# A bidirectional gated recurrence whose levels are built from short runs to long by gate products

**Profiler page.** One profiled execution on the slowest core, in us unless ns is written; L12 is line 12 of the kernel. 1 busy time (PEld: TensorE's weight loads), 2 busy tenths in 40 slices (PEclk: granted clock), 3 DMA queues, 4 the chain that ended last, 5 costly groups with the idle time before them and its releaser, 6 DMA issues.

```text
span 4003.4 us, 45224 instructions
## 1 busy us (share of the span) xinstructions
PE 3770.0 (94%) x16592; PEld 2950.0 (74%) x16592; DVE 1923.7 (48%) x2651; ACT 1364.1 (34%) x2086; POOL 256.1 (6%) x154
## 2 busy tenths in 40 slices
PE   6999699999999999999999988999998989799999
PEld 5888488878887777888566576788875667577887
DVE  7742677343335554332365567533336364854333
ACT  3222332232324553222433343323234334333221
POOL 2000200000000000000011001100001010120000
PEclk8999899999999999999999898999999989899999
DMA  7843288333332213333212131333331212123332
GB/s 269 268 120 97 68 260 270 105 90 98 96 96 70 62 48 90 99 91 98 81 38 70 27 81 41 88 96 98 95 99 52 57 35 71 40 74 89 99 91 88
DMA packets 639948, 390.85 MB, mean 98 GB/s; under 512 B 17856, under 2 KB 601408, under 8 KB 638656
## 3 DMA queue, kind: packets, MB, share of 16 engines
q1 hardware_dynamic: 634432, 376.82, 31.8%
q10 hardware_dynamic: 5376, 12.14, 0.9%
HBM read 386.81 MB, written 2.10 MB: 97 GB/s over the span
## 4 chain that ended last, share of the span: by engine, by line
PE 87%; DVE 7%; issue 2%; ACT 2%; POOL 1%; DMA 0%; ACTq 0%; DVEq 0%; POOLq 0%
PE bank L1950 24%; PE bank L1951 24%; PE bank L1952 24%; PE bank L2129 2%; PE bank L2090 1%; PE bank L1965 1%; DVE wb_lo L1398 1%; PE bank L1967 1%; PE bank L1966 1%; PE bank L2122 1%; DVE w_lo L1241 1%; POOL ssum L664 1%; PE bank L2260 1%; PE bank L1976 1%; PE bank L2071 1%
## 5 line engine op out<-in xcount | busy, mean ns | idle before, releaser
L1241 DVE TENSOR_TENSOR w_lo<-stage,w_hi 128x1024 fp32r<-128x1024 f32 x564 | 695.9, 1234 | 1436.5 <-ACT w_hi L727 1435.9
L1950 PE MATMUL bank<-h_hi,w_hi 128*128 128x512 f32 x3008 | 1207.3, 401 | 37.1 <-DVE h_lo L1497 27.3
L1951 PE MATMUL bank<-h_lo,w_hi 128*128 128x512 f32 x3008 | 1183.2, 393 | 0.0
L1952 PE MATMUL bank<-h_hi,w_lo 128*128 128x512 f32 x3008 | 1182.3, 393 | 0.0
L727 ACT ACTIVATE w_hi<-stage 128x1024 fp32r<-128x1024 f32 x564 | 596.6, 1058 | 1223.4 <-PE bank L1952 1215.4
L1950 PEld LDWEIGHTS bank<-h_hi,w_hi 128*128 128x128 f32 x3008 | 574.0, 191 | 175.3 <-DVE h_lo L1497 29.5
L1951 PEld LDWEIGHTS bank<-h_lo,w_hi 128*128 128x128 f32 x3008 | 573.3, 191 | 124.0 <-issue 8.1
L1952 PEld LDWEIGHTS bank<-h_hi,w_lo 128*128 128x128 f32 x3008 | 571.9, 190 | 122.5
L1952 PE MATMUL bank<-a_hi,w_lo 128*128 128x512 f32 x1056 | 410.8, 389 | 0.0
L1950 PE MATMUL bank<-a_hi,w_hi 128*128 128x512 f32 x1056 | 410.8, 389 | 0.0
L1951 PE MATMUL bank<-a_lo,w_hi 128*128 128x512 f32 x1056 | 410.8, 389 | 0.0
(11 more groups left out here) (270 smaller groups left out, 3854.3 us busy)
## 6 DMA issues: line engine op xcount, KB each, us to landing
stage<-in_ffn_w_in SPq DMA_DIRECT2D x176, 512.0 KB, 3.8
stage<-in_w_in SPq DMA_DIRECT2D x108, 512.0 KB, 3.9
stage<-in_w_gate_up SPq DMA_DIRECT2D x88, 512.0 KB, 3.7
ada_stage<-in_ada_w SPq DMA_DIRECT2D x128, 256.0 KB, 4.1
work<-in_ada_w SPq DMA_DIRECT2D x128, 256.0 KB, 5.5
stage<-in_ffn_w_out SPq DMA_DIRECT2D x64, 512.0 KB, 3.5
stage<-in_w_down SPq DMA_DIRECT2D x32, 512.0 KB, 3.7
stage<-in_ffn_w_out SPq DMA_DIRECT2D x32, 384.0 KB, 3.1
```

The costliest lines, as they stand in the source:

```text
L1241: nc.vector.tensor_tensor(lo, stage[:, slot * WORDS:(slot + 1) * WORDS], hi.bitcast(F32), ALU.subtract).then_inc(w_lo_ready, 1)
L1950: nc.tensor.matmul(dst, wh, chunk(hi, k), start=first and a == 0, stop=False)
L1951: nc.tensor.matmul(dst, wh, chunk(lo, k), start=False, stop=False)
L1952: ins = nc.tensor.matmul(dst, wl, chunk(hi, k), start=False, stop=last and a == len(ks) - 1)
```

**Starting point.**

| | before |
|---|---|
| device time, median of 3 (lowest to highest) | 4005.09 us (4004.41 to 4006.65) |
| the profiled execution | 4005.21 us, span 4003.4 us |
| busy: TensorE, VectorE, ScalarE, GpSimd | 3770.0 (94%), 1923.7 (48%), 1364.1 (34%), 256.1 (6%) us |
| the chain of work that ended last | TensorE 87%, VectorE 7%, issue 2%, ScalarE 2%, GpSimd 1% |
| idle of TensorE just before the score matmuls (L2221) | 60.2 us |
| mean granted TensorE clock | 0.964 |

**Task.**

```python
def forget(z, lb):
    f = lb + (1.0 - lb) * sigmoid(z)
    return 1.0 - f, log(f)                      # keys, log of the gate
k_f, lf_f = forget(f_fwd_in, lb_fwd)
k_b, lf_b = forget(f_bwd_in, lb_bwd)
# per head, with cum = cumsum(log_f) along the tokens:
#   scores[t, s] = sum_k q[t,k] * exp(cum[t,k] - cum[s,k]) * key[s,k]   for s <= t
#   o[t] = sum_s scores[t, s] * v[s]
o_fwd = hgrn2_chunk_scan(q, k_f, v, lf_f)
o_bwd = flip(hgrn2_chunk_scan(flip(q), flip(k_b), flip(v), flip(lf_b)))
o = rmsnorm(o_fwd + o_bwd, g_on) * sigmoid(g_in)
```

**Change tried.** Levels run the other way, from 0 over 1 to 256. Keys and queries are kept in place in `H_K` and `H_B` (queries already multiplied by one gate); to go from run length h to 2h, four half-width products per level multiply half of them with the product of the gates of the neighbouring run (`h_totals`, made once per layer ahead of the passes by pairwise products). Logarithms, running sums, arguments and exponentials are gone. For runs under 128 ScalarE copies the two halves of the keys into one tile; the six shortest levels go through the masked copy of VectorE, and ScalarE copies the other four. On TensorE every level is followed by a piece of a filler (two of the eight chunks of a gate projection, 6 matmuls, or the branch projection), so that a pass has two fillers in pieces and one whole at its end. Cut to its core (long removed blocks, which stand in the functions above, are left out):

```diff
+        LEVELS = [0, 1, 2, 4, 8, 16, 32, 64, 128, 256]
+        MASKED = 6
         def hv(ap, h):
             return ap.rearrange("p (n t h) -> p n t h", t=2, h=h)
...
+        def h_totals(i, h):
+            if h == 1:
+                return wk(H_F + i)
+            first = H_T * S + 4 * (S - 2 * (S // h))
+            return work[:, first + i * (S // h):first + (i + 1) * (S // h)]
+        def h_all_totals(h):
+            if h == 1:
+                return wk(H_F, 4)
+            first = H_T * S + 4 * (S - 2 * (S // h))
+            return work[:, first:first + 4 * (S // h)]
+        def h_halves(first, h, rows, c):
+            start, width = first * S + c * P, 2 * S + h
+            ap = work[rows, start:start + 2 * width].rearrange("p (t w) -> p t w", t=2)[:, :, 0:P]
+            ap = ap.rearrange("p t (n k) -> p t n k", k=2 * h)[:, :, :, 0:h]
+            return ap.rearrange("p t n h -> p n t h")
+        def h_turns(e):
+            return wk(H_I + e % 2)
+        def h_keys(p, e, c, rows):
+            h = LEVELS[e]
+            if not h:
+                return wk(H_SUM + p)[rows, c * P:(c + 1) * P]
+            if h >= P:
+                return wk(H_K + p + (2 if c * P // h % 2 else 0))[rows, c * P:(c + 1) * P]
+            return h_turns(e)[rows, c * P:(c + 1) * P]
+        def h_queries(p, e, c, rows):
+            h = LEVELS[e]
+            if not h:
+                return wk(H_Q + p)[rows, c * P:(c + 1) * P]
+            if h >= P:
+                run = c * P // h
+                return wk(H_B + p + (0 if run % 2 else 2))[rows, (run ^ 1) * h:((run ^ 1) + 1) * h]
+            return h_halves(H_B + p, h, rows, c)
...
+        def h_own(p, hp):
+            return h_scores(p, hp)[:, 0:4 * (S + P)].rearrange("p (b w) -> p b w", w=S + P)[:, :, 0:P]
+        def h_bank(e, hp, c):
+            if e == 9:
                 return bank[2 * hp + c // 2][:, (c % 2) * 256:(c % 2) * 256 + 256]
+            return bank[2 * (e % 3) + hp][:, c * P:(c + 1) * P]
...
+            def recurrence(p):
+                base = n.level // len(LEVELS)
+                f = H_PASS[p]
+                def keys(e):
+                    if e == 1:
+                        act.wait_ge(hinit_ready, 5 * (base // 2) + 1)
+                    else:
+                        act.wait_ge(hfac_ready, H_UPDATES * base + 4 * (e - 2) + 2)
+                    if n.level + e >= 2:
+                        act.wait_ge(hscored, 2 * (n.level + e - 1) if e >= 2 else 2 * n.level)
+                    for half in range(2):
+                        nc.scalar.activation(hv(h_turns(e), LEVELS[e])[:, :, half],
+                                             hv(wk(H_K + 2 * half + p), LEVELS[e])[:, :, half], ACT.Copy)                             .then_inc(hkeys_ready, 1)
+                for e in range(1, MASKED):
+                    keys(e)
+                fill(f)
+                keys(MASKED)
+                keys(MASKED + 1)
+                for e in range(MASKED, len(LEVELS)):
+                    h = LEVELS[e]
+                    if e == len(LEVELS) - 1:
+                        fill(f + 1)
+                    for hp in range(2):
+                        act.wait_ge(hscored, 2 * (n.level + e) + hp + 1)
+                        if e == MASKED:
+                            act.wait_ge(hmerged, 2 * MASKED * base + 2 * MASKED - 1 + hp)
+                        if h < P:
+                            own = h_own(p, hp)
+                            got = bank[2 * (e % 3) + hp][:].rearrange("p (b c) -> p b c", b=TB)
+                            for i in range(P // h):
+                                rows, cols = slice(i * h, (i + 1) * h), slice((i ^ 1) * h, ((i ^ 1) + 1) * h)
+                                nc.scalar.activation(own[rows, :, cols], got[rows, :, cols], ACT.Copy) \
+                                    .then_inc(hcopied, 1)
+                        else:
                             for c in range(TB):
-                                col = (256 if c < 2 else 0) if lv == 1 else (c ^ 1) * P
-                                width = 256 if lv == 1 else P
-                                nc.scalar.activation(h_scores(hp, c)[:, col:col + width], h_bank(lv - 1, hp, c),
+                                run = c * P // h ^ 1
+                                nc.scalar.activation(h_chunk(p, hp, c)[:, run * h:(run + 1) * h], h_bank(e, hp, c),
                                                      ACT.Copy).then_inc(hcopied, 1)
-                    if lv - 2 in fills:
-                        fill(fills[lv - 2])
                 n.level += len(LEVELS)
...
+                fill(f + 2)
+                act.wait_ge(hout_done, 2 * base + 2)
+                nc.scalar.activation(wk(H_OUT + p), bank[4][:], ACT.Copy).then_inc(hout_copied, 1)
...
                 n.table = ""
-                table("natural_log_exp_and_others")
-                act.wait_ge(f_ready, l + 1)
-                nc.scalar.activation(wk(H_F, 4), wk(H_F, 4), ACT.Ln).then_inc(lnf_ready, 1)
                 for c in H_ORDER[6:]:
                     project("hgrn", c, wk(c))
                 branch_high(H_FILL)
-                level_exps(2 * l, 0)
                 parts([token_rows(H_V, t) for t in range(TB)])
                 fill(H_FILL)
-                recurrence(0, H_FILL_AT[0])
-                recurrence(1, H_FILL_AT[1])
+                recurrence(0)
+                recurrence(1)
                 roots(hgrn_norms(l))
                 fill(H_FILL + 7)
                 act.wait_ge(hgated, l + 1)
-                splits([wk(H_I + c) for c in range(2)], 3)
+                splits([wk(H_OUT + c) for c in range(2)], 3)
...
+            def gates(l):
+                for c in range(4):
+                    f = wk(H_F + c)
+                    link(nc.vector.tensor_scalar(f, f, lb[:, 4 + c:5 + c], lb[:, c:c + 1], ALU.mult, ALU.add))
+                link(nc.vector.tensor_scalar(wk(H_K, 4), wk(H_F, 4), -1.0, 1.0, ALU.mult, ALU.add))
+            def totals(first, last):
+                for h in LEVELS[first:last]:
+                    runs = h_all_totals(h // 2).rearrange("p (n t) -> p n t", t=2)
+                    link(nc.vector.tensor_tensor(h_all_totals(h), runs[:, :, 0], runs[:, :, 1], ALU.mult))
+            def decayed_queries():
+                for p in range(2):
+                    for back in range(2):
+                        nc.vector.tensor_tensor(wk(H_B + 2 * (1 - back) + p), wk(H_Q + p), wk(H_F + 2 * back + p),
+                                                ALU.mult).then_inc(hinit_ready, 1)
+            def recurrence(p):
+                base = n.level // len(LEVELS)
+                f = H_PASS[p]
+                def longer(e):
+                    g = LEVELS[e - 1]
+                    if e <= MASKED + 2:
+                        dve.wait_ge(hkeys_ready, H_KEYS * base + 2 * (e - 1))
+                    else:
+                        dve.wait_ge(hscored, 2 * (n.level + e))
+                    for chunk_, half, back in ((H_K, 0, 0), (H_K + 2, 1, 1), (H_B, 0, 1), (H_B + 2, 1, 0)):
+                        if chunk_ == H_B:
+                            dve.wait_ge(hscored, 2 * (n.level + e))
+                        part = hv(wk(chunk_ + p), g)[:, :, half]
+                        total = h_totals(2 * back + p, g).rearrange("p (n t) -> p n t", t=2)
+                        other = total[:, :, 1 - half:2 - half].to_broadcast([P, S // (2 * g), g])
+                        nc.vector.tensor_tensor(part, part, other, ALU.mult).then_inc(hfac_ready, 1)
+                def merge(e):
                     for hp in range(2):
-                        dve.wait_ge(hscored, 2 * (n.level + lv) + hp + 1)
-                        if lv == 2 and pair:
-                            dve.wait_ge(hcopied, 24 * pair)
-                        m = hmask[:, (lv - 2) * P:(lv - 1) * P]
+                        dve.wait_ge(hscored, 2 * (n.level + e) + hp + 1)
+                        m = hmask[:, (7 - e) * P:(8 - e) * P]
                         m = m.rearrange("p (o c) -> p o c", o=1).to_broadcast([P, TB, P])
-                        if lv > 2:
-                            dve.wait_ge(hmerged, 16 * pair + 2 * (lv - 3) + hp + 1)
-                        nc.vector.copy_predicated(sq[:, hp * S:(hp + 1) * S].rearrange("p (b c) -> p b c", b=TB), m,
-                                                  bank[2 * (lv % 2) + hp][:].rearrange("p (b c) -> p b c", b=TB)) \
+                        if e:
+                            dve.wait_ge(hmerged, 2 * MASKED * base + 2 * (e - 1) + hp + 1)
+                        nc.vector.copy_predicated(h_own(p, hp), m,
+                                                  bank[2 * (e % 3) + hp][:].rearrange("p (b c) -> p b c", b=TB)) \
                             .then_inc(hmerged, 1)
...
+                for e in range(len(LEVELS)):
+                    if e + 1 < len(LEVELS) and e >= 1:
+                        longer(e + 1)
+                    if e < MASKED:
```

(153 more changed lines are left out.)

**Estimate beforehand.** VectorE was taken to bound TensorE in the four recurrence passes. Per layer, 70 us ideal plus 19 us of idle, clock and switching gives 89 against 116: 27 us less, 54 in all, so 3951 us, range 3928 to 3982.

**After the run.** The kernel now needs 1.8% less time.

The changed kernel takes 3933.09 us (median; 3931.05 to 3934.36) against 4005.56 us before (the median of four runs here): 72.5 us less, a ratio of 0.9819 with a 95% interval of 0.9803 to 0.9834. The profiled execution took 3933.5 us with a span of 3931.6 us, and the mean granted clock rose from 0.964 to 0.972.

The account below looks back on a forecast made before the run.

Parts of the forecast that it names:

- The main cause: Gated recurrence passes: VectorE's level, about 4 us, bounds TensorE; without arguments and exponentials it falls to about 2.8 us.
- one length of level, 4 us: Old passes: VectorE's arguments, factors and masked merge, about 1.36 us each, make 4 us per level.
- idle that remains: New passes: 0.4 us over six masked levels, about 2 us each at level six and pass start; 7 us per pass.
- The term for clock and switching: Each layer of the new kernel: about 5 us for a clock not quite full and switching between kinds of matmul.
- The ideal of 70 us per layer: TensorE per layer: six fillers 40 us, twenty levels' scores 23 us, two output products about 7 us.
- half clock counted as a loss of its own: Old passes: of at most 46 us per layer to win, 30 us is idle and 16 us half clock.
- The rival that did not come true: Each level: keys, ScalarE's copy, scores, queries, merge run serially, near 5 us; about 4010 us; slower by over 0.2%: 0.03.

**Why the prediction was right, and where its sizes were off.**

**The main cause, as forecast.** The prediction said that VectorE's work per level (about 4 us: arguments of exponentials, factors, masked copy) bounds the passes, and that the change makes it short enough to hide beside scores and a piece of filler. That is the main cause of the 72.5 us: in a masked level VectorE went from 3.98 to 2.56 us, while TensorE has 2.68 us of work in each level with its piece, and TensorE's idle before the score matmuls fell from 60.2 to 5.4 us. Adding 1.35 us back to VectorE in eight levels of each pass of the new kernel, with all else kept, cost 36.9 us (3970.0 us); taking 1 us away from it in five levels of a pass, by copying only 8 of each 128 columns, moved the time by 1.4 us (3931.65 us).

**What the 4 us per level leave out.** The masked levels are not all of it. Of the 60.2 us of idle before the scores, 22.4 stood between the first and the second scores of the four passes (6.13 and 5.05 us in each layer), where VectorE made running sums that the change takes away; from first to second scores it was 8.1 and 7.0 us and is 2.68. This fits the 15.7 us that lie between the old recurrence with pieces (3985.7 us) and the new one with its level lengthened to 3.95 us (3970.0 us); that it is their cause is read from the traces, and no run changed this start alone. One path through the runs adds up to the whole: 19.9 us for the pieces in the old recurrence, 15.7 us for the new recurrence at the old length of level, 36.9 us for the shorter level. The prediction named one length of level, 4 us, for all of the old pass; its forecast did not suffer, as it summed the work of the new kernel.

**Both halves are needed.** Pieces of filler in the old kernel alone gave 3985.7 us (20 us less than before), since VectorE's level stayed at 3.98 us and TensorE waited 1.23 us in it. The new recurrence with whole fillers gave 3988.4 us (17 us less), since eight levels of a pass then have 1.1 us of scores beside 2.6 us of VectorE, and TensorE falls to half clock in them; with five matmuls of no use in each of those levels, which kept most scores at full clock, it took 3969.7 us. The two gains add to 37 us; the other 35 come only when short level and pieces stand together. The prediction put no price on either half by itself.

**The term that was mis-sized: idle that remains.** The prediction gave each pass of the new kernel 7 us of new idle, 14 us per layer, from VectorE's level of 2.8 us against TensorE's 2.5 us and from about 2 us each at the start of a pass and at level six (these terms add up to 5.8 to 6.4 us, and were rounded up). In the two passes of layer 0 together it was 2.7 us: 0.46, 1.13 and 1.12 us. VectorE's level was summed from listed lengths, of which neighbours overlap (four products listed at 1.42 us take 1.34 us until the next one starts, two masked copies listed at 1.33 take 1.22), so it came out 0.24 us too long; the piece of filler came out 0.25 us too short (1.59 us measured, 1.34 predicted, as six spacings). With 2.56 us for VectorE against 2.68 us for TensorE the order is reversed, and the small wait of every level is none. That is 11 us per layer, 22 in all, more than the 18 us by which the forecast (3951 us) missed.

**The term for clock and switching** was 5 us per layer, without a row behind it. Twenty pieces at 0.25 us over their six spacings make those 5 us; most of the 0.25 us stands at the two ends of a piece, where matmuls start 0.33 us apart in place of 0.23 (2368.52 to 2368.86 and 2369.78 to 2370.11 in the changed kernel). The clock had no part, as it was granted at 1.00 in both passes. That the size came out is partly luck. The ideal of 70 us per layer, with all work back to back, was somewhat short (80.8 less 2.7 idle and 5 switching leaves 73), which works the other way. Together: 73 + 2.7 + 5 = 80.8 us per layer where 89 were predicted.

**The step that failed: half clock counted as a loss of its own.** The prediction split the 46 us per layer that could be won into 30 us of idle and 16 us of half clock. In the old kernel the two are not separate: a masked level lasted 3.98 us because of VectorE, with scores of 2.08 us as with scores of 1.16 us, and the slow scores only ate into TensorE's idle. With seven matmuls of no use behind most levels without a filler the scores of the old kernel were quick again and the time fell by 5.5 us only (3999.5 us), where 15 us of busy time had been saved in the scores and 32 us of half clock were forecast for the two layers. Some of those matmuls delayed the next scores, so the clock's own share may be larger. The total was not hurt by this, as idle and half clock went together.

**The rival that did not come true.** A chain of keys, copy by ScalarE, scores, queries and masked copy of near 5 us per level, with no gain, would have needed each step to wait for the one before it. They did not: ScalarE's copies of keys (two per level, 0.76 us together) run while VectorE makes queries and masked copies, and TensorE waited for ScalarE 0.5 us in all four passes.

**What to carry to other kernels.**

When two engines alternate through a chain of small levels, compare start-to-start times of both per level; the longer one sets the level, and here filler work paid most in pieces that made TensorE just the longer one (2.68 against 2.56 us). A placement of fillers and a shorter partner engine can be worth little each and much together, so test them as a pair. Where another engine sets the pace, a slow matmul costs only what goes beyond the idle time it fills. And look at the start of a pass by itself: its first step can be another length than the rest.

**What was not expected of the hardware.**

In the new kernel with whole fillers, scores went from 1.16 to 2.08 us after two or three levels with nothing else in them and gaps of 0.9 to 1.5 us (second half of the first pass of layer 0); the granted clock of that pass was 0.81. With a piece of filler in every level and gaps of 1.2 us (VectorE's level lengthened), nearly all scores stayed at 1.16 us and the granted clock was 0.97. The two lengths of the same scores belong to the two levels of the clock, 1.2 and 2.4 GHz. The Trainium skill, "TensorE: Matmul & The Clock Gate", in its Part 1 (The HAM clock gate), describes this gate: the throttled rate is the default and activity lifts it. The trace agrees, with 2.08 against 1.16 us. In a chain that waits for the scores, keeping the array active was worth 18.7 us: five matmuls of no use per level without a filler took the new kernel with whole fillers from 3988.4 to 3969.7 us. In the old kernel, where VectorE hardly waited for the scores (1.6 us in all), seven such matmuls gave 5.5 us.
